# A sixth slot for the weight ring, and own-token units moved between steps, in a two-mixer backbone layer

## The chip, the cores and the metric

The kernel runs on all 8 cores of one Trainium2 chip. Each core computes the output of its own 32 of the 256 latent tokens and needs nothing from the others. The metric is device time in microseconds of the slowest core.

## The reference

One layer over 256 latent tokens and 256 context tokens of width 2048. Everything is fp32.

```
h   = rms_norm(x, norm_g) * (1 + scale) + shift          # shift, scale, gate from silu(c) @ w_ada + b_ada
(a_q, a_i, a_ff, a_fb, a_g, b_q, b_k, b_v, b_rf, b_rb, b_g, m_a, m_b) = split(h @ w_in)
# first mixer: 16 heads, keys and decays from a_ff and a_fb, raster order
o_a = bidirectional_scan(a_q, 1 - f_f, 1 - f_b, a_i, log f_f, log f_b, context states)
# second mixer: 4 heads of 256, decays from a rank-16 product, column-major order
o_b = bidirectional_scan(b_q / 16, b_k, b_k, b_v, lf_f, lf_b, context states)
o_a, o_b = rms_norm by head * gain * silu(a_g or b_g)
y   = sigmoid(m_a) * (o_a @ w_pa) + sigmoid(m_b) * (o_b @ w_pb)
out = rms_norm(x + gate * (y @ w_out), final_norm_g)
```

The scan is a gated linear recurrence: S_t = diag(f_t) S_{t-1} + k_t v_t', o_t = S_t' q_t.

## The kernel before, in words

**Weights as one stream.** All weights come as 256 loads of 128 x 2048 fp32 (1 MiB each), in the order of `STREAM`. There are two kinds. An "M" load is one of 216 own-token units: 2048 weight columns' part for 128 rows of the contraction, used by one set of narrow matmuls (32 token columns, fp32, eight instructions) of TensorE at L680, L665 ("bq") or L657 ("ai"). Units belong to groups, in the order mod0, mod1, bq, aq, bg, gate, mb, ag, ma, bv, pb, ai, pa, out (ma is cut in two around bv). A "K" load is one of 40 blocks of key columns; ScalarE makes its high part (`split_hi`, L986, in halves), VectorE the low part (`split_lo`, L1247), and TensorE multiplies the halves with the hidden tokens in three products (`key_half`, L852, L854, L855).

**Where loads go.** SyncE (SP) issues the stream in order (L541 to L561). Before each load it waits until the slot that the load takes is free: until unit j was used (L548), until the low split of block j was made (L550), and some others. `USED_UP` lists which use frees a slot for which load, `places()` turns it into a slot for each load. The ring has 5 slots (`RING`); at the end of the weighing steps a sixth place comes free (slot 14, the hidden sums' place), with the end of "bv" one more (slot 13), and late in the kernel some more.

**Steps.** After a head part (mod0, mod1, bq, and half of the second mixer's keys) TensorE goes through 40 steps (`K_STEPS`). In step k it does the key products of block k, then the units of `STEP_UNITS[k]`, then the side steps of `side_steps(k)`. Steps 0 to 7 have half a block, a new block every second step; from step 8 on there is a block in each step, with 384 token columns in even steps and 512 in odd ones. What the steps hold beside that:

- steps 0 to 10, the second mixer: "z", the decays' product (L772), "tp" and "pm", turned and permuted keys (L756, L762), "out", the scores outside the core's own half (L781), which needs the keys of VectorE's `outside_b` (L1369 to L1396). ScalarE makes the decays (L1107 to L1126), with GpSimd's addition in between (L604).
- steps 11 to 18: the second mixer's levels ("lev" 0 to 7), with buffers `q_all`, `k_lev_b` and `q_lev_b` in `b_state`. They are idle from then on.
- steps 21 to 26, the weighing steps: "g", in which hidden tiles are turned (L715), copied by ScalarE (L1170) and weighed with the scores (L724), three a step.
- from step 9 on VectorE makes one direction of a head of the first mixer a step (`head_a`, L1500 to L1531). The last two operations of the first one need the first mixer's queries in place (`queries_here`), which are turned two steps after the last "aq" unit's step ("aqT") and written by ScalarE (L1092).
- steps 33 to 38: the levels of twelve heads of the first mixer.

Each engine's work is written out in order, for all steps. ScalarE's order in its turn k is: the high splits of block k, the sigmoid of the keys of step k-1, a finished group's part, the side steps of step k-1. VectorE's is: the low splits, side steps, `head_a`, `outside_b`.

**How many units a step has** is `units_in(k)`: 3, and 4 in the weighing steps. Two of the 168 units ahead of "ai" are left for after step 39 (`LEFT`), where one follows each of the first levels of the last four heads. After that come the weighing of the first mixer (16 tiles, L700 to L705, with one "ai" unit each), "pa" and "out".

Of the kernel before, what the change touches and what calls it, by code (L numbers as in the profile page):

```python
# [41 lines left out]
B_TILES = B_HEADS * B_DK // P  # L42
# [8 lines left out]
UNIT = 2048  # L51
A_LEVELS = OWN.bit_length() - 1
B_LEVELS = HALF.bit_length() - 1
# [3 lines left out]
SPARE = 5  # L57
SPARE_SLOT = RING + LATE_RING

SUMS = 4  # L60
FF_L = SLOTS - MID
NB = B_TILES * HALF
# [20 lines left out]
LEV_STEP = OUT_STEP + B_TILES  # L83
UNPERM_STEP = LEV_STEP + B_LEVELS + 2
G_STEP = UNPERM_STEP + 1
G_PER_STEP = 3
G_STEPS = -(-KT // G_PER_STEP)


def units_in(k):  # L90

    return 4 if G_STEP <= k < G_STEP + G_STEPS else 3


STEP_UNITS, _u = [], M_HEAD
# [11 lines left out]
STREAM, USED_UP = [], []  # L107
# [7 lines left out]
for _k in range(K_STEPS):  # L115

    if _k < B_TILES and _k % 2:
        STREAM.append(("K", KEY_HALVES + (_k + 1) // 2))
    elif _k > B_TILES:
        STREAM.append(("K", _k))  # L120
    if _k < B_TILES and _k % 2 == 0:
        USED_UP.append((None, ("K", KEY_HALVES + _k // 2)))
    elif _k >= B_TILES:
        USED_UP.append((None, ("K", _k)))
    for _u in STEP_UNITS[_k]:
        STREAM.append(("M", _u))

        if _u == STEP_UNITS[-1][1]:
            USED_UP.append((RING, ("L", KT // 4 - 1)))
        USED_UP.append((None, ("M", _u)))  # L130

        if _u == LAST_UNIT["bv"]:
            USED_UP.append((SPARE_SLOT, ("M", _u)))
    if _k == G_STEP + G_STEPS - 1:
        USED_UP.append((SPARE_SLOT + 1, ("G", KT - 1)))
STREAM += [("M", i) for i in REST_UNITS]
# [2 lines left out]
AT = {what: n for n, what in enumerate(STREAM)}  # L139


def places():


    def m_units(name):
        return [("M", FIRST_UNIT[name] + i) for i in range(KT)]
    freed = [(slot, None) for slot in range(RING)] + USED_UP


    low = [(RING + i, ("L", 4 * i + 3)) for i in range(LATE_RING // 2)]  # L150
    scores = [(SPARE_SLOT + i, ("S", i == SPARE - 1)) for i in range(2, SPARE)]
    left = [(None, ("M", i)) for i in REST_UNITS[:LEFT]]
    freed += low[1:2] + left + scores + low[2:]

    for turn in range(KT + 2):
        if turn < KT and turn % 4 == 3:
            freed.append((RING + LATE_RING // 2 + turn // 4, ("T", turn)))
        if turn >= 2:
            freed.append((None, m_units("ai")[turn - 2]))
    freed += [(None, what) for what in m_units("pa") + m_units("out")]  # L160
    found, fills = [], [0] * (SPARE_SLOT + SPARE)
    for n in range(len(STREAM)):
        slot, what = freed[n]
        if slot is None:
            assert AT[what] < n
            slot = found[AT[what]][0]
        found.append((slot, fills[slot], what))
        fills[slot] += 1
    return found


PLACES = places()


def end_step(name):
# [118 lines left out]
def build_program():  # L294
# [27 lines left out]
    with ExitStack() as stack:  # L322
# [3 lines left out]
        def sem(name):  # L326
            return stack.enter_context(nc.semaphore(name))
# [79 lines left out]
        sc_a = region_a.take(TILES * CH).rearrange("p (t n) -> p t n", t=TILES)  # L407
# [14 lines left out]
        region_b = Carve(sb("b_state", [P, 7680]))  # L422
# [25 lines left out]

        region_a.at, region_b.at = a_mark, 2 * TILES * CH
        raw += [g_flat, region_b.tensor[:, UNIT:2 * UNIT], region_a.take(UNIT), region_b.take(UNIT),  # L450
                sc_a.rearrange("p t n -> p (t n)")]
        region_a.at += UNIT
        g_a = [region_a.take(CH)] + [region_b.take(CH) for _ in range(SUMS - 1)]


        consts, fold_here = sem("consts"), sem("fold_here")
        x_here, rows_here = [sem(f"x_here{t}") for t in range(TILES)], [sem(f"rows_here{i}") for i in range(4)]
        raw_here = [sem(f"raw_here{i}") for i in range(SPARE_SLOT + SPARE)]
        c_here, sc_ready, sc_hi_done, sc_done = sem("c_here"), sem("sc_ready"), sem("sc_hi_done"), sem("sc_done")
        memset_done, gk_zero, gk_here = sem("memset_done"), sem("gk_zero"), sem("gk_here")  # L460
        gk_hi_done, gk_split = sem("gk_hi_done"), sem("gk_split")
# [6 lines left out]
        m_used, m_read = sem("m_used"), [sem("m_read0"), sem("m_read1")]  # L468
        hi_done, lo_done, half_used = sem("hi_done"), sem("lo_done"), sem("half_used")
# [17 lines left out]
        def arrived(eng, what):  # L487
            slot, before, _ = PLACES[AT[what]]
            eng.wait_ge(raw_here[slot], 16 * (before + 1))
# [9 lines left out]
        def bank_filled(eng, key):  # L499
            bank, before = USE[key]  # L500
            eng.wait_ge(bank_done[bank], before + 1)
            return ps[bank]
# [38 lines left out]
        @block.sync  # L541
        def _(sp):
            for n, (slot, _, content) in enumerate(PLACES):
                if content is not None:

                    was, j = content
                    if was == "M":
                        sp.wait_ge(m_used, j + 1)  # L548
                    elif was == "K":
                        sp.wait_ge(lo_done, 2 * j + 2)  # L550
                    elif was == "G":
                        bank_filled(sp, ("gM", j))
                    elif was == "S":
                        sp.wait_ge(sc_done if j else sc_ready, 1)
                        if j:
                            sp.wait_ge(sc_low_done, TILES - 1)
                    elif was == "L":
                        sp.wait_ge(tail_sum, j + 1)
                    else:
                        bank_filled(sp, ("gaT", j))  # L560
                sp.dma_start(raw[slot][:, :], w_d[n]).then_inc(raw_here[slot], 16)  # L561
            for half in range(2):
                sp.wait_ge(out_ready, half + 1)
                at = slice(half * (CH // 2), (half + 1) * (CH // 2))
                sp.dma_start(out_d[:, at], m_tmp[:, at]).then_inc(out_saved, 16)
            sp.wait_ge(out_saved, 32)
# [63 lines left out]
        def _(pe):  # L630
            def group_unit(u):
# [20 lines left out]
                if name == "ai":  # L652
                    after_read(pe, ("gaM", kt))
                    for i in range(4):
                        for j in range(4):
                            head = 4 * j + i
                            mm = pe.matmul(bank[j * OWN:(j + 1) * OWN, i * P:(i + 1) * P],  # L657
                                           g_a[kt % SUMS][:, head * OWN:(head + 1) * OWN], w[:, head * P:(head + 1) * P],
                                           start=kt == 0 and i == 0, stop=kt == KT - 1, skip_group_check=True)
# [582 lines left out]
        def _(dve):  # L1242
# [16 lines left out]
            n = 2 * A_HEADS  # L1259
# [22 lines left out]
            for part in range(2):  # L1282
# [10 lines left out]
                for s in range(2):  # L1293
                    at = mod[:, 1, s, k0:k0 + KT // 2]
# [6 lines left out]
                for kt in range(k0, k0 + KT // 2):  # L1301
# [6 lines left out]
                    n = PARTS_EARLY + (kt - k0) // 2  # L1308
# [236 lines left out]
            def level_a(batch, i):  # L1545

                base, size = BATCHES[batch][0] * OWN, (BATCHES[batch][1] - BATCHES[batch][0]) * OWN
                dve.drain()
                if i == 0:
                    if batch:  # L1550
                        bank_filled(dve, ("alev", 0, A_LEVELS))
                    else:
                        dve.memset(tail_a, 1.0)
                    dve.tensor_tensor(k_lev_a[0][:, base:base + size], kA[:, base:base + size],
                                      kA[:, CH + base:CH + base + size], ALU.add).then_inc(alev_ready, 1)
                    return
                lv = i - 1
                s = 1 << lv
                n = size // (2 * s)
                if i >= 2:  # L1560
                    bank_filled(dve, ("alev", batch, i - 2))
                elif batch:
                    bank_filled(dve, ("alev", 0, A_LEVELS))
                q_out, k_out = q_lev_a[i % 2], k_lev_a[i % 2]
                dve.tensor_tensor(strided(q_out, base, pair_dims(s, n)), strided(qA, base, pair_dims(s, n)),
                                  strided(fA, base, pair_dims(s, n, CH)), ALU.mult)
                if lv == 0:
                    dve.tensor_copy(strided(k_out, base, pair_dims(s, n)),
                                    strided(kA, base, pair_dims(s, n, CH))).then_inc(alev_ready, 1)
                else:  # L1570
                    dve.tensor_tensor(strided(k_out, base, pair_dims(s, n)), strided(kA, base, pair_dims(s, n, CH)),
                                      strided(tail_a, base, pair_dims(s, n, CH)), ALU.mult).then_inc(alev_ready, 1)
                dve.drain()
                if lv < A_LEVELS - 1:
                    grow_a(base, size, lv)
# [85 lines left out]
            for k in range(K_STEPS + 1):  # L1661
# [5 lines left out]
                for step in before:  # L1667
                    kind, i = step[0], (step[1] if len(step) > 1 else None)
# [46 lines left out]
            def weighted_in(kt):  # L1715
                bank = bank_filled(dve, ("gaM", kt))
                if kt >= SUMS:

                    dve.wait_ge(m_used, FIRST_UNIT["ai"] + kt - SUMS + 1)
                dve.tensor_copy(g_a[kt % SUMS], bank[:, :]).then_inc(read_of(("gaM", kt)), 1)  # L1720

# [158 lines left out]
```

## Time and profile before

| | us |
|---|---|
| median of 2 runs | 913.63 (910.42 to 916.85) |
| profiled execution | 914.42 |
| its span, slowest core (core 4) | 912.5 |
| spans of the 8 cores | 897.6 to 912.5 |

The profiled execution's own time is its span and 1.9 us around it. A granted clock of 1 is 2.4 GHz for TensorE.

### The profile page before, as it was taken

To read this page: it belongs to the slowest core of one execution; us is meant where nothing else is said; L and a number is where in the kernel's file an instruction comes from. 1 tells how busy PE (TensorE), PEld (TensorE's weight loads), DVE (VectorE), ACT (ScalarE), POOL (GpSimd) and SP (SyncE) were. 2 spreads that over 40 slices of the span, in tenths; PEclk is the share of its full clock that TensorE was granted. 3 is DMA by queue.
4 is the path that set the end of the run, shared out by engine and by line. 5 is a ranking of instruction groups with operands and counts; after the bars stand their busy time and mean duration, and the time that the engine had idled before them with its cause. 6 is when DMAs were issued, how large, how long until landed. Compare 5 with 4: busy or idle time off the path is not lost.

```text
span 912.5 us, 15155 instructions; the slowest of 8 cores (897.6 to 912.5 us)
## 1 busy us (share of the span) xinstructions
PE 808.9 (89%) x5453; PEld 541.5 (59%) x5453; DVE 412.0 (45%) x944; ACT 256.2 (28%) x416; POOL 58.0 (6%) x64
## 2 busy tenths in 40 slices
PE   1486999888999999999989999999999997899774
PEld 0032556554576767587757777677787783677320
DVE  0205115236766868786344443434455556433000
ACT  2236125227677421212122222212322211111100
POOL 1000010202221100000000000000000003400000
PEclk9997999899998989889999999989989998999886
DMA  8999998998996988798889696998897798999995
GB/s 265 346 343 339 317 342 305 319 339 304 300 319 204 325 274 257 270 322 278 282 284 322 242 334 231 301 344 310 284 338 301 302 340 275 326 349 347 328 323 226
DMA packets 39208, 277.41 MB, mean 304 GB/s; under 512 B 4752, under 2 KB 5088, under 8 KB 5856
## 3 DMA queue, kind: packets, MB, share of 16 engines
q1 hardware_dynamic: 37152, 268.71, 86.0%
q0 software_dynamic: 1264, 3.53, 1.4%
q10 hardware_dynamic: 720, 4.21, 1.4%
q8 instruction: 45, 0.74, 0.3%
q14 instruction: 27, 0.22, 0.1%
HBM read 276.17 MB, written 0.26 MB: 303 GB/s over the span
## 4 chain that ended last, share of the span: by engine, by line
PE 58%; DMA 29%; DVE 4%; ACT 3%; issue 2%; DVEq 2%; ACTq 1%; SPq 1%; POOL 0%; POOLq 0%
DMA raw<-weights 26%; PE bank L680 12%; PE bank L852 12%; PE bank L855 11%; PE bank L854 11%; DMA raw_late<-weights 4%; PE bank L657 2%; PE bank L705 2%; PE bank L700 2%; PE bank L701 1%; PE bank L715 1%; ACT w_hi L986 1%; DVE w_lo L1247 1%; PE bank L826 1%; SPq L561 1%
## 5 line engine op out<-in xcount | busy, mean ns | idle before, releaser
L852 PE MATMUL bank<-h_hi,w_hi 128*128 128x512 f32 (+1 forms) x640 | 248.5, 388 | 8.5 <-DVE w_lo L1247 8.5
L855 PE MATMUL bank<-h_hi,w_lo 128*128 128x512 f32 (+1 forms) x640 | 243.8, 381 | 0.0
L854 PE MATMUL bank<-h_lo,w_hi 128*128 128x512 f32 (+1 forms) x640 | 243.4, 380 | 0.0
L1247 DVE TENSOR_TENSOR w_lo<-raw,w_hi 128x1024 fp32r<-128x1024 f32 x76 | 91.9, 1224 | 191.5 <-ACT w_hi L986 190.9
L986 ACT ACTIVATE w_hi<-raw 128x1024 fp32r<-128x1024 f32 x76 | 79.1, 1055 | 296.8 <-DMA raw<-weights 256.3
L852 PEld LDWEIGHTS bank<-h_hi,w_hi 128*128 128x128 f32 x640 | 126.9, 198 | 35.3 <-issue 20.6
L855 PEld LDWEIGHTS bank<-h_hi,w_lo 128*128 128x128 f32 x640 | 126.3, 197 | 16.1
L854 PEld LDWEIGHTS bank<-h_lo,w_hi 128*128 128x128 f32 x640 | 126.7, 198 | 14.7
L680 PE MATMUL bank<-raw,small 128*32 128x512 f32 x256 | 46.0, 810 | 46.1 <-DMA raw<-weights 34.9
L680 PE MATMUL bank<-raw,h_own 128*32 128x512 f32 x616 | 80.5, 650 | 3.8 <-DMA raw<-weights 3.8
L680 PEld LDWEIGHTS bank<-raw,small 128*32 128x32 f32 x256 | 6.9, 123 | 72.6 <-issue 72.6
L680 PEld LDWEIGHTS bank<-raw,h_own 128*32 128x32 f32 x616 | 17.4, 115 | 47.0 <-issue 47.0
L680 PE MATMUL bank<-raw,e_state 128*32 128x512 f32 x168 | 27.2, 754 | 5.8 <-DMA raw<-weights 4.0
L604 POOL TENSOR_TENSOR a_state<-a_state,b_state 128x512 f32<-128x512 f32 x16 | 21.0, 1332 | 115.2 <-ACT b_state L1118 115.2
L623 POOL TENSOR_TENSOR h_sum_a<-h_hi,h_lo 128x512 f32<-128x512 f32 x16 | 20.3, 1307 | 102.5 <-PE bank L855 85.2
L626 POOL DMA_DIRECT2D e_state<-rows x4 | 2.2, 540 | 377.0 <-DVEq L1629 175.0
L1215 ACT ACTIVATE w_hi<-bank 128x512 fp32r<-128x512 f32 x16 | 9.6, 597 | 58.3 <-PE bank L715 58.3
L1083 ACT ACTIVATE a_state<-bank 128x384 f32<-128x384 f32 (+1 forms) x32 | 17.4, 544 | 16.7 <-PE bank L855 11.5
L1712 DVE TENSOR_TENSOR w_lo<-bank,w_hi 128x512 fp32r<-128x512 f32 x16 | 11.1, 692 | 22.9 <-ACT w_hi L1215 22.6
L1530 DVE TENSOR_TENSOR a_state<-a_state 128x352 f32<-128x352 f32 (+1 forms) x32 | 19.8, 620 | 2.5
L680 PE MATMUL bank<-raw_late,e_state 128*32 128x512 f32 x104 | 16.6, 728 | 2.5 <-DMA raw_late<-weights 2.5
L705 PE MATMUL bank<-sc_lo,w_hi 128*128 128x512 f32 x64 | 18.4, 411 | 0.0
(259 smaller groups left out, 904.5 us busy)
## 6 DMA issues: line engine op xcount, KB each, us to landing
raw<-weights SPq DMA_DIRECT2D x211, 1024.0 KB, 10.9
b_state<-weights SPq DMA_DIRECT2D x21, 1024.0 KB, 12.2
raw_late<-weights SPq DMA_DIRECT2D x18, 1024.0 KB, 13.0
a_state<-weights SPq DMA_DIRECT2D x6, 1024.0 KB, 12.8
xs<-tokens ACTq DMA_DIRECT2D x4, 1024.0 KB, 24.2
e_state<-rows POOLq DMA_DIRECT2D x5, 256.0 KB, 8.2
e_state<-level_masks_b POOLq DMA_DIRECT2D x1, 448.0 KB, 7.6
b_state<-decay_weights POOLq DMA_DIRECT2D x6, 64.0 KB, 8.7
```

The costliest lines, as they stand in the source:

```text
L604: pool.tensor_tensor(fB[n % 2], fB[n % 2], zab[n % 2], ALU.add).then_inc(lf_ready, 1)
L623: pool.tensor_tensor(h_sum_a[:, kt, :], h_hi[:, kt, :].bitcast(F32), h_lo[:, kt, :].bitcast(F32), ALU.add).then_inc(tail_sum, 1)
L657: mm = pe.matmul(bank[j * OWN:(j + 1) * OWN, i * P:(i + 1) * P], g_a[kt % SUMS][:, head * OWN:(head + 1) * OWN], w[:, head * P:(head + 1) ...
L680: mm = pe.matmul(bank[j * OWN:(j + 1) * OWN, :], lhs, w[:, j * CH:(j + 1) * CH], start=kt == 0, stop=kt == KT - 1)
L700: pe.matmul(bank[:, :], hi, sc_hi[t], start=t == 0, stop=False)
L705: mm = pe.matmul(bank[:, :], hi, sc_lo[:, t, :], start=False, stop=t == TILES - 1)
L852: pe.matmul(dst, hi, h_hi[:, kt, first_slot:SLOTS], start=n < 2 * B_TILES and i == 0 or kt == 0, stop=False)
L854: pe.matmul(dst, hi, h_lo[:, kt, first_slot:SLOTS], start=False, stop=False)
L855: mm = pe.matmul(dst, lo, h_hi[:, kt, first_slot:SLOTS], start=False, stop=n < 2 * B_TILES and i == KT // 2 - 1 or kt == KT - 1)
L986: act.activation(w_hi[half][:, :], w[:, half * (UNIT // 2):(half + 1) * (UNIT // 2)], ACT.Copy).then_inc(hi_done, 1)
L1247: dve.tensor_tensor(w_lo[half][:, :], raw[slot][:, half * (UNIT // 2):(half + 1) * (UNIT // 2)], w_hi[half][:, :].bitcast(F32), ALU.subtra ...
L1530: dve.tensor_tensor(e[:, 0:o0], e[:, 0:o0], k[:, 0:o0], ALU.mult).then_inc(kk_read, 1)
```

## The change

It does four things. Units: steps 1, 3, 5, 6 and 7 get 2 in place of 3, the weighing steps 5 in place of 4; `LEFT` becomes 1. All later units move to other steps with it: "aq" ends in step 6 (before 5), "bg" in 12 (10), "gate" in 17 (15), "mb" in 22 (21), "ma" in 34 (35); "ag" and "bv" end where they did. A slot: 2048 columns of `b_state` from 5376 on, over the idle level buffers, are slot 18 (`WIDE`). Its first load (number 116, in step 18's part of the stream) waits for the last level's matmuls; its last is the one of unit 12 of "bv", used in step 31. `places()` then skips the places it would free. A wait: VectorE waits for that last use ahead of the first level of the first mixer, in step 33, since those levels' buffers lie there too.

```diff
+WIDE = SPARE_SLOT + SPARE
+WIDE_AT, WIDE_END = 5376, 30
 def units_in(k):
-    return 4 if G_STEP <= k < G_STEP + G_STEPS else 3
+    if k < B_TILES:
+        return 3 if k in (0, 2, 4) else 2
+    return 5 if G_STEP <= k < G_STEP + G_STEPS else 3
...
+    if _k == LEV_STEP + B_LEVELS:
+        USED_UP.append((WIDE, ("V", B_LEVELS)))
...
-    found, fills = [], [0] * (SPARE_SLOT + SPARE)
-    for n in range(len(STREAM)):
-        slot, what = freed[n]
+    found, fills = [], [0] * (WIDE + 1)
+    for slot, what in freed:
+        if len(found) == len(STREAM):
+            break
         if slot is None:
-            assert AT[what] < n
+            assert AT[what] < len(found)
             slot = found[AT[what]][0]
+            if slot == WIDE and AT[what] >= AT[("K", WIDE_END)]:
+                continue
         found.append((slot, fills[slot], what))
...
+WIDE_LAST = [STREAM[n] for n, (slot, _, _) in enumerate(PLACES) if slot == WIDE][-1]
...
-                sc_a.rearrange("p t n -> p (t n)")]
+                sc_a.rearrange("p t n -> p (t n)"), region_b.tensor[:, WIDE_AT:WIDE_AT + UNIT]]
...
                         sp.wait_ge(lo_done, 2 * j + 2)
+                    elif was == "V":
+                        bank_filled(sp, ("lev", j))
...
                         dve.memset(tail_a, 1.0)
+
+                        kind, at = WIDE_LAST
+                        if kind == "M":
+                            dve.wait_ge(m_used, at + 1)
+                        else:
+                            dve.wait_ge(lo_done, 2 * at + 2)
```

## Rows read from the trace of the kernel before

**Rows 1.** The page: span and busy shares, then the span in 40 slices.
```profile
span 912.5 us, 15155 instructions; the slowest of 8 cores (897.6 to 912.5 us)
...
PE 808.9 (89%) x5453; PEld 541.5 (59%) x5453; DVE 412.0 (45%) x944; ACT 256.2 (28%) x416; POOL 58.0 (6%) x64
...
PEclk9997999899998989889999999989989998999886
DMA  8999998998996988798889696998897798999995
```
**Rows 2.** The page, chain that ended last, by engine.
```profile
...
PE 58%; DMA 29%; DVE 4%; ACT 3%; issue 2%; DVEq 2%; ACTq 1%; SPq 1%; POOL 0%; POOLq 0%
```
**Rows 3.** Span and mean granted clock by core.
```profile
...
core 4: 912.5 us, clock 0.919
```
**Rows 4.** Stretches: length, busy PE, PEld, DVE, ACT, POOL; PEclk, DMA share, GB/s.
```profile
...
178.80:217.00 38.20, 32.18 (x188) 19.30 (x187) 16.57 (x38) 16.50 (x29) 2.50 (x2) 0.98 1.00 342
217.00:264.80 47.80, 46.86 (x297) 27.75 (x294) 33.70 (x111) 33.73 (x67) 10.16 (x8) 0.95 0.92 301
264.80:311.50 46.70, 44.83 (x296) 32.87 (x295) 35.93 (x105) 32.20 (x54) 9.40 (x8) 0.92 0.80 259
311.50:462.00 150.50, 145.12 (x940) 107.33 (x938) 102.57 (x199) 28.98 (x41) 1.07 (x2) 0.90 0.85 286
462.00:576.70 114.70, 110.08 (x718) 81.92 (x718) 52.21 (x120) 28.08 (x43) 0.54 (x1) 0.96 0.80 281
576.70:744.70 168.00, 168.00 (x1105) 126.61 (x1102) 83.68 (x189) 40.23 (x56) 0.54 (x1) 0.92 0.88 311
```
**Rows 5.** Waits of TensorE, 163 to 264.8 us: total, times, longest.
```profile
...
PE bank L781 <- DVE b_state L1396: 4.4, 2, 3.4
PE bank L680 <- DMA raw<-weights: 3.8, 2, 2.6
PE bank L852 <- DVE w_lo L1247: 3.2, 1, 3.2
```
**Rows 6.** Waits of TensorE, 264.8 to 462 us.
```profile
...
PE bank L852 <- DVE w_lo L1247: 3.3, 3, 1.8
PE bank L781 <- DVE b_state L1396: 1.9, 1, 1.9
```
**Rows 7.** Waits of TensorE, 462 to 576.7 us.
```profile
...
PE bank L715 <- ACT b_state L1170: 3.3, 3, 1.2
PE bank L852 <- DVE w_lo L1247: 2.1, 1, 2.1
PE bank L724 <- ACT b_state L1170: 1.3, 1, 1.3
```
**Rows 8.** Groups of instructions by line, 217 to 264.8 us.
```profile
...
L680 PE MATMUL bank<-raw,h_own 128*32 128x512 f32 x96 | 13.1, 653 | 0.0
```
**Rows 9.** Groups of instructions by line, 462 to 576.7 us.
```profile
...
L680 PE MATMUL bank<-raw,h_own 128*32 128x512 f32 x192 | 24.1, 648 | 0.0
```
**Rows 10.** Chain that ended last in order of time: start, us, what.
```profile
...
190.21 10.96 DMA raw<-weights
...
517.05 15.19 DMA raw<-weights
...
870.51 33.17 DMA raw_late<-weights
```
**Rows 11.** Timeline of ScalarE, steps 8 and 9.
```profile
...
269.92 0.60 ACT L1092 ACTIVATE small<-bank 128x512 f32<-128x512 f32 x1 [0.24 <-issue]
...
287.60 0.39 ACT L1148 ACTIVATE b_state<-bank 128x256 f32<-128x256 f32 x1 [0.19 <-issue]
```
**Rows 12.** Timeline of VectorE, steps 9 and 10.
```profile
...
283.92 1.28 DVE L1531 TENSOR_TENSOR a_state<-small,a_state 128x32 f32<-128x32 f32 x1
...
286.36 0.42 DVE L1369 TENSOR_TENSOR_SCAN b_state<-b_state,cols 128x128 f32<-128x128 f32 x1
...
292.39 2.36 DVE L1247 TENSOR_TENSOR w_lo<-raw,w_hi 128x1024 fp32r<-128x1024 f32 x2
```

More of the change, by code:

```diff
@@ L160, in places @@
     freed += [(None, what) for what in m_units("pa") + m_units("out")]
-    found, fills = [], [0] * (SPARE_SLOT + SPARE)
-    for n in range(len(STREAM)):
-        slot, what = freed[n]
+    found, fills = [], [0] * (WIDE + 1)
+    for slot, what in freed:
+        if len(found) == len(STREAM):
+            break
         if slot is None:
-            assert AT[what] < n
+            assert AT[what] < len(found)
             slot = found[AT[what]][0]
+            if slot == WIDE and AT[what] >= AT[("K", WIDE_END)]:
+                continue
         found.append((slot, fills[slot], what))
         fills[slot] += 1
+    assert len(found) == len(STREAM)
     return found
 PLACES = places()
+WIDE_LAST = [STREAM[n] for n, (slot, _, _) in enumerate(PLACES) if slot == WIDE][-1]
 def end_step(name):
@@ L457, in build_program @@
         x_here, rows_here = [sem(f"x_here{t}") for t in range(TILES)], [sem(f"rows_here{i}") for i in range(4)]
-        raw_here = [sem(f"raw_here{i}") for i in range(SPARE_SLOT + SPARE)]
+        raw_here = [sem(f"raw_here{i}") for i in range(WIDE + 1)]
         c_here, sc_ready, sc_hi_done, sc_done = sem("c_here"), sem("sc_ready"), sem("sc_hi_done"), sem("sc_done")
```

## The prediction

> **What bounds the kernel now.** I read the page first. TensorE is busy for 89% of the span and the DMA slices stand at 8 or 9 tenths almost throughout [rows 1], so neither has room for much, and the chain that ended last runs over both, 58% TensorE and 29% DMA [rows 2]. The cores' spans differ by 15 us; core 4 is the slowest, with a mean granted clock of 0.919 [rows 3], and all that follows is read from it. The program has 40 steps. I laid stretches over them [rows 4]: steps 1 to 3, 4 to 7, 8 to 10, 11 to 20, the weighing steps 21 to 26, and 27 to 39. The reader is to see two things. TensorE's busy time is nearly the whole of each stretch but the first. The DMA share is 1.00 in steps 1 to 3 and 0.92 in steps 4 to 7, and only 0.80 in the weighing steps. So the early steps have too many loads for their length, and the weighing steps have queue time left over: 20% of 114.7 us, some 23 us.
>
> Then the waits of TensorE, which say what a better distribution could save. In steps 0 to 7 they are 4.4 us on VectorE's outside keys (L781), 3.8 us on loads (L680) and 3.2 us on a key split (L852) [rows 5]; in steps 8 to 20 they are 3.3 us on key splits and 1.9 us on L781 [rows 6]; in the weighing steps 3.3 and 1.3 us on ScalarE's copies of the turned hidden tiles, and 2.1 us on a key split [rows 7]. From step 27 to step 38 there is none: TensorE is busy for 168.00 of 168.00 us [rows 4]. All removable waits together are some 19 us of 912.5, which is the most that this change can find.
>
> **The change, part by part.** The same 216 units and 256 loads remain; the sum is over what moves.
>
> (1) Five units leave steps 1, 3, 5, 6 and 7, and six join steps 21 to 26; one fewer is left for the last levels. The early units cost 13.1 us for 96 matmuls, eight to a unit, so 1.09 us each [rows 8]; five are 5.5 us. The late ones cost 24.1 us for 192 matmuls, 1.0 us each [rows 9]; six are 6.0 us. Nothing lies beside a unit on TensorE, so both are on the path where TensorE sets the pace.
>
> (2) Do steps 1 to 7 give all of it back, and their waits too? Step 1 loses its third unit, and with it the longer of the two waits for a load, 2.6 us of the 3.8 [rows 5]. But TensorE then comes sooner to the first outside scores at L781 and waits there. That wait hangs on the key load that landed at 201.17 us [rows 10]: ScalarE splits it before it makes the first decays, and VectorE's outside keys come behind those. This load stands one place earlier in the new stream. In this stretch the queue was full and moved 342 GB/s [rows 4], a 1.049 MB load in 3.07 us; so the first outside scores, and step 4 with them, come 3.1 us sooner, not the 2 x 1.09 + 2.6 = 4.8 us that TensorE alone would give by then. In steps 5 to 7, one unit fewer each, ScalarE, GpSimd and VectorE hand one head part after another along: four steps took 47.8 us, 11.95 each, in which ScalarE was busy 33.73 us [rows 4], 8.4 a step, with its waits on GpSimd and drains between. I credit 0.8 us of 1.09 in each, 2.4 us. Sum of steps 1 to 7: -5.5 us (bounds: -3.1, if the hand-over sets the pace, and -12.5, if the waits of rows 5 go as well, but for 3.2 and 1.2 us of step 0, which is unchanged). Of this nothing is net gain: 5.5 us of units left.
>
> (3) A step moved that the description does not speak of: the first mixer's queries ("aq") now end in step 6, not 5, so their turn is in step 8, not 7. ScalarE writes them behind the decays of step 8. Before they were written at 269.92 us [rows 11], well ahead of the first head in VectorE's step 9, whose last two operations need them. Now the write follows the copy that started at 287.60 us [rows 11], so it ends near 288.8 us. VectorE is in order: it had finished this head's scores at 285.2 us and began the outside keys at 286.36 [rows 12]; it will instead wait to 288.8, do the two operations, and begin near 290.5, some 4.1 us later. Queued behind are the outside keys of this step and the two low splits that TensorE's step 10 needs (from 292.39 us [rows 12]). TensorE has about 2 us of slack there and less at the next L781, where it waits 1.9 us already [rows 6]. I take +2.3 us (bounds 0 and +4.1).
>
> (4) The sixth slot enters behind the last level of the second mixer, at load 116. Its wait stands in SP's queue ahead of the loads behind it, that of keys 21 among them; the level's matmuls come right behind the units whose slots SP awaits anyway, so I cost it at nothing; without that cover the 2.1 us wait would double. The extra slot lets a load start while before all slots were full, and keys 21 are issued behind the second unit of step 19 and not the third, with one load fewer ahead. The 2.1 us wait for the split in step 21 [rows 7] goes: -2.1 us (bounds 0, and -5.4 if the 3.3 us of rows 6 went too; their structure is unchanged).
>
> (5) Steps 21 to 26: +6.0 us of units. The waits there: the key load took 15.19 us from issue to landing, four loads ahead of it [rows 10], and ScalarE's copies stand behind its split. With five ahead it takes 3.1 us more, while the step grows by 1.0: 2.1 us later in a step before which the queue had stood idle, and no later where it still runs from the step before. Only the shorter, 384-column steps wait at all, three of them. Half of 2.1 on some, a shortened wait on others: +0.8 us (bounds -4.6, all waits of L715 and L724 gone, and +13, below).
>
> (6) The new wait of VectorE ahead of the first level of the first mixer is for a unit used in step 31 and asked for in step 33, some 25 us later at 168.0/13 us a step: nothing. One unit fewer at the last levels: those are set by VectorE, I take -0.3 us of the 1.0. At the end the last load waits for slots that the next to last product frees, and takes 33.17 us of queue [rows 10]; a stream one load further on saves little of it, -0.6 us (bounds 0 and -3.1, a whole load).
>
> Sum: -5.5 + 2.3 - 2.1 + 6.0 + 0.8 - 0.9 = +0.6 us. The profiled execution took 914.42 us (912.5 of span and 1.9 around it): 915.0. It lay 0.8 us above the median of the two runs, 913.63, so against that I predict 914 us.
>
> **A rule of the Trainium skill.** The queue's idle time comes back in every weighing step, 20% of the stretch [rows 4]. The Trainium skill (Perfetto Trace Analysis, "Optimization Strategy") says that a gap which repeats on the engine that ought to be saturated can mean too few buffers. By that rule the sixth slot should pay the whole 20%, 22.9 us, and the time would be 891 us. The trace bears it out only for the queue: TensorE is busy 110.08 of 114.70 us there, and an idle queue beside a busy TensorE costs nothing. What the rule would bring is the first rival.
>
> **Rivals.** *A, the waits go.* If the slot and the lighter early steps let every key load land in time, the waits of rows 5 to 7 go, but for the 4.4 us of step 0: 11.4 - 4.4 + 5.2 + 6.7 = 18.9 us, less 0.5 us of dearer units: 896 us; a half of it would be 905. For it: ScalarE's long waits are for loads. Against it: L781 hangs on a chain of engines, and (3) lengthens it. Chance 0.15, mostly near the half.
> *B, the weighing steps become DMA bound; slower.* They must now carry 36 loads, 37.8 MB. If the queue can't go above its pace there, 281 GB/s [rows 4], because the key slot still frees only once a step, they take 134.4 us and not 114.7: +19.7 in place of 6.8, and the time is 927 us; with (3) at its upper bound 929. It decides when the key load lands later than the end of its step's units. For it: the pace in that stretch has never been higher. Against it: 342 GB/s in steps 1 to 3 would do 37.8 MB in 110.5 us, and the new slot fills just the idle part. Chance 0.12.
> *C, the clock.* In the fully busy steps the granted clock is 0.90 to 0.92, in the weighing steps 0.96 [rows 4]. If denser weighing steps ran at 0.90, their 121 us of work would take 8 us more: 922 us. Chance 0.08.
> *D, the slot goes unused in effect* (SP is in order, and it waits for the same units): (4) is 0 and (5) has +2.1 us in three steps, 6.3 in place of 0.8: 922 us. Chance 0.05.
>
> **How the numbers follow.** The likeliest case has 0.60, 914 us, with 909 to 919 of its own. The range takes in the half of A and all but the end of B: 903 to 925. A measurement tells about 2% from no change here, 18 us: faster means under 895, slower over 932. Only the whole of A comes near the one, only B with more mishaps the other: 0.04 faster, 0.93 within, 0.03 slower.
>
> **What the profile after would show.** Right: waits on L680 in steps 0 to 7 down to about 1.2 us, those on L781 not smaller; a wait of VectorE at the e-times-k operation (the queries) of the first head, some 4 us; no wait of step 21's keys; the weighing steps at about 121 us and a DMA share of 0.90 or more; steps 27 to 38 as before, 168 us. The prediction is wrong if L781 waits vanish, if the weighing steps stay near 115 us or pass 128, or if the steps from 27 on change length.

## The result, and the profile after

The changed kernel is slower: 925.32 us, median of 11 runs, against 916.69 us for the kernel before, median of 10 runs on the same chip. The ratio is 1.0101 (95% interval 1.0071 to 1.0132), some 9 us. In a few executions one die ran at a lower clock and the time was some per cent longer; every ratio and interval here leaves these out, the medians do not. The forecast was 914 us with a range of 903 to 925. The change cost some 9 us where +0.6 was forecast, and the time lies 0.3 us outside the range. That it lies outside at all is partly chance: the forecast started from 913.63 us for the kernel before, which took 916.69 us in these runs. The step that failed does not hang on that.

The page of the changed kernel, beside [rows 1]:

```profile
span 926.8 us, 15156 instructions; the slowest of 8 cores (907.3 to 926.8 us)
...
PE 818.1 (88%) x5453; PEld 549.8 (59%) x5453; DVE 411.2 (44%) x944; ACT 256.1 (28%) x416; POOL 57.4 (6%) x64
...
PEclk9997998898999888888999889889989988999895
DMA  8999999996757798879999888998797978899995
```

This profiled execution took 928.36 us. TensorE has as many matmuls as before (x5453), yet it is busy for 818.1 us against 808.9 [rows 1]: the same work took more time. PEclk has 17 digits of 8 where [rows 1] has 10, and core 4's mean clock went from 0.919 [rows 3] to 0.905:

```profile
core 4: 926.8 us, clock 0.905
```

The same six stretches of core 4 as in [rows 4], laid over the steps anew (length, busy PE, PEld, DVE, ACT, POOL, then PEclk, DMA share and GB/s):

```profile
179.50:215.10 35.60, 30.76 (x173) 19.04 (x172) 16.91 (x38) 17.19 (x30) 2.50 (x2) 0.94 0.97 338
215.10:261.10 46.00, 43.92 (x270) 27.54 (x267) 32.80 (x110) 33.12 (x65) 10.14 (x8) 0.95 0.62 227
261.10:309.80 48.70, 45.04 (x301) 33.76 (x297) 36.35 (x106) 32.47 (x54) 8.73 (x8) 0.93 0.76 259
309.80:457.60 147.80, 147.03 (x941) 109.58 (x938) 102.53 (x199) 29.32 (x41) 1.08 (x2) 0.88 0.84 286
457.60:588.10 130.50, 122.13 (x768) 87.79 (x765) 51.74 (x122) 27.81 (x42) 0.54 (x1) 0.90 0.90 300
588.10:760.80 172.70, 172.70 (x1106) 128.03 (x1103) 83.28 (x188) 40.21 (x56) 0.54 (x1) 0.90 0.87 299
```

Against [rows 4]: steps 1 to 3 are 2.6 us shorter, 4 to 7 are 1.8, 8 to 10 are 2.0 longer, 11 to 20 are 2.7 shorter. Up to step 21 core 4 is 4.4 us ahead. Then the weighing steps take 130.50 us and not 114.70: 15.8 more for six units of about 1 us. Steps 27 to 38, in which no step's contents changed, take 172.70 and not 168.00. The DMA share of the weighing steps did go from 0.80 to 0.90, as forecast.

One core is one sample, so I read the same boundaries from the traces of all eight cores and averaged (worked out, us a core):

```
steps               1-3    4-7    8-10   11-20   21-26   27-38
before              38.8   48.7   45.9   146.6   112.5   168.3
after               36.1   45.7   48.6   146.2   125.1   169.9
difference          -2.7   -2.9   +2.6    -0.4   +12.6    +1.6
TensorE idle, after-before, steps 21-26: 6.7 - 3.9 = +2.8
```

Their sum is +10.8; the part ahead of step 1 gives 0.4 back and the part behind step 38 gives 1.0, and the mean span went from 905.7 to 915.1. The weighing steps alone lose more than the whole kernel does.

What TensorE waited for on core 4, for [rows 5] (only from 179.5 us on, without step 0), [rows 6] and [rows 7]:

```profile
PE bank L797 <- DVE b_state L1412: 5.6, 4, 3.5
PE bank L778 <- ACT b_state L1164: 0.8, 1, 0.8
PE bank L696 <- DMA raw<-weights: 0.5, 1, 0.5
...
PE bank L797 <- DVE b_state L1412: 3.2, 1, 3.2
PE bank L868 <- DVE w_lo L1263: 1.2, 3, 0.5
...
PE bank L731 <- ACT b_state L1186: 5.3, 3, 2.5
PE bank L740 <- ACT b_state L1186: 3.1, 1, 3.1
```

Lines stand some 16 further down in the changed file: L696 is the units' L680, L797 the outside scores' L781, L868 the key products' L852, L731 and L740 the weighing's L715 and L724, L1186 ScalarE's copy of the turned tiles. Three readings of the forecast are there to see. The 2.6 us wait for a load in step 1 is 0.5. The waits at L797 are not smaller but larger. The 2.1 us wait of step 21 for its keys is gone. What grew is the wait on ScalarE's copies, 8.4 us for 4.6 in [rows 7]. The chain of the weighing steps tells what the copies wait for (start, us, what):

```profile
...
517.75 18.49 DMA raw<-weights
536.53 1.85 ACTq L1092
538.57 0.49 ACT a_state L1099
539.35 0.61 ACT b_state L1186
540.09 1.04 PE bank L731 x4
541.13 1.71 PE bank L740 x8
542.84 0.85 PE bank L731 x4
543.69 0.89 PE bank L740 x8
...
562.41 18.75 DMA raw<-weights
```

SP issues the key load of step 25 at 517.75, last of the six that it sends from 513.12 on. It lands 18.49 us later, where the one of [rows 10] took 15.19. ScalarE, in order, makes the high split, the key sigmoid and only then the first copy; TensorE, done with its units, waits. What this costs is told in the experiments.

### The profile page after: what moved, and what is told of

Same layout as the page of the kernel before. It is cut to its first block, busy times and chain, and to the rows that moved or that the text cites. A ratio compares the mean times of both kernels' runs of the same rounds, so it can differ in the third digit from the quotient of the medians.

```text
span 926.8 us, 15156 instructions; the slowest of 8 cores (907.3 to 926.8 us)
## 1 busy us (share of the span) xinstructions
PE 818.1 (88%) x5453; PEld 549.8 (59%) x5453; DVE 411.2 (44%) x944; ACT 256.1 (28%) x416; POOL 57.4 (6%) x64
## 4 chain that ended last, share of the span: by engine, by line
PE 55%; DMA 28%; DVE 5%; ACT 4%; issue 3%; DVEq 2%; ACTq 2%; SPq 1%; POOL 1%; POOLq 0%
DMA raw<-weights 25%; PE bank L696 11%; PE bank L868 11%; PE bank L870 11%; PE bank L871 11%; DMA raw_late<-weights 3%; PE bank L673 2%; PE bank L721 2%; PE bank L716 1%; PE bank L717 1%; PE bank L731 1%; ACT w_hi L1002 1%; DVE w_lo L1263 1%; PE bank L842 1%; PE bank L740 1%
## 5 line engine op out<-in xcount | busy, mean ns | idle before, releaser
L868 PE MATMUL bank<-h_hi,w_hi 128*128 128x512 f32 (+1 forms) x640 | 251.5, 393 | 4.4 <-DVE w_lo L1263 4.4
L870 PE MATMUL bank<-h_lo,w_hi 128*128 128x512 f32 (+1 forms) x640 | 246.0, 384 | 0.0
L1263 DVE TENSOR_TENSOR w_lo<-raw,w_hi 128x1024 fp32r<-128x1024 f32 x74 | 89.4, 1224 | 199.8 <-ACT w_hi L1002 199.6
L1002 ACT ACTIVATE w_hi<-raw 128x1024 fp32r<-128x1024 f32 x74 | 76.9, 1055 | 300.1 <-DMA raw<-weights 204.9
L868 PEld LDWEIGHTS bank<-h_hi,w_hi 128*128 128x128 f32 x640 | 128.4, 201 | 32.3 <-issue 17.0
L696 PE MATMUL bank<-raw,small 128*32 128x512 f32 x256 | 43.3, 769 | 49.4 <-DMA raw<-weights 38.6
L696 PE MATMUL bank<-raw,h_own 128*32 128x512 f32 x576 | 78.1, 658 | 2.1 <-DMA raw<-weights 2.1
L696 PEld LDWEIGHTS bank<-raw,small 128*32 128x32 f32 x256 | 6.9, 121 | 74.7 <-issue 74.6
L696 PEld LDWEIGHTS bank<-raw,h_own 128*32 128x32 f32 x576 | 16.6, 116 | 43.1 <-issue 43.1
L696 PE MATMUL bank<-raw,e_state 128*32 128x512 f32 x160 | 24.1, 695 | 3.9 <-DMA raw<-weights 2.9
L740 PE MATMUL bank<-small,b_state 128*128 128x128 f32 x128 | 19.0, 297 | 3.1 <-ACT b_state L1186 3.1
L740 PEld LDWEIGHTS bank<-small,b_state 128*128 128x128 f32 x128 | 17.7, 214 | 3.3 <-issue 3.3
## 6 DMA issues: line engine op xcount, KB each, us to landing
b_state<-weights SPq DMA_DIRECT2D x30, 1024.0 KB, 10.9
```

The source lines that it names most:

```text
L696: mm = pe.matmul(bank[j * OWN:(j + 1) * OWN, :], lhs, w[:, j * CH:(j + 1) * CH], start=kt == 0, stop=kt == KT - 1)
L740: mm = pe.matmul(bank[:, 0:P], hT[kt % 2][:, t * P:(t + 1) * P], sc_b[:, t, :], start=t == 0, stop=t == TILES - 1)
L868: pe.matmul(dst, hi, h_hi[:, kt, first_slot:SLOTS], start=n < 2 * B_TILES and i == 0 or kt == 0, stop=False)
L870: pe.matmul(dst, hi, h_lo[:, kt, first_slot:SLOTS], start=False, stop=False)
L1002: act.activation(w_hi[half][:, :], w[:, half * (UNIT // 2):(half + 1) * (UNIT // 2)], ACT.Copy).then_inc(hi_done, 1)
L1263: dve.tensor_tensor(w_lo[half][:, :], raw[slot][:, half * (UNIT // 2):(half + 1) * (UNIT // 2)], w_hi[half][:, :].bitcast(F32), ALU.subtra ...
```

## Experiments

The chip of the result is called chip 1 here. Three more were used, one for each group of runs, and each timed the kernel before beside the variants: its median was 899.95 us on chip 2, 898.31 on chip 3 and 899.18 on chip 4. All three grant a higher clock than chip 1 did (before, core 4: 0.957 on chip 3, not 0.919), so times are not compared across chips, only ratios. Stretches of the kernel before were traced on chips 1 and 3 alone; where a stretch of chip 2 or 4 stands beside one of chip 3, the text says so. Idle time here is the time inside a stretch in which TensorE is not busy, a mean of the eight cores unless a core is named. The expectations call theories by letters. K: the key load leaves behind too many loads, lands late, and everything behind it waits. U: the extra units' matmuls are the cost, through the clock. Q: a fuller queue and the sixth slot cost something themselves.

**The slot without the units.** `units_in` of before, all else of the change.

```diff
-    if k < B_TILES:
-        return 3 if k in (0, 2, 4) else 2
-    return 5 if G_STEP <= k < G_STEP + G_STEPS else 3
+    return 4 if G_STEP <= k < G_STEP + G_STEPS else 3
```

> The sixth slot of the change, with the units of the kernel before (3 a step, 4 in the weighing steps). Theory U (the own-token units that came into the weighing steps cost their own time and lower the granted clock there): nothing of that is here, so 0 to -3 us against before (ratio 0.997 to 1.000), the weighing steps (mean of the cores) at 112 us or less, clock there about 0.966. Rival Q (it is the fuller DMA queue that costs, by way of the clock or of shared bandwidth): 1 to 5 us slower than before, clock in the weighing steps 0.95 or lower.

Ratio 0.9928 (0.9902 to 0.9954), 6.5 us: the slot by itself makes the kernel faster, by more than either theory allowed. Q falls.

**The units without the slot.** The same edit the other way round, in the kernel before.

> The units moved as in the change, with five slots and no sixth. Theory U: as slow as the change or slower, +8 to +13 us against before, weighing steps at 125 us or more, because six loads a step must go through five slots and key loads land later. Rival Q: better than the change, +3 to +7 us, since the queue has its gaps again.

Ratio 1.046 (1.043 to 1.0489), some 39 us, by far the largest effect in the study and far beyond the +8 to +13 us expected. The slowest core's weighing steps, and what TensorE waited for in them:

```profile
456.80:613.80 157.00, 122.55 (x766) 93.57 (x766) 52.38 (x122) 27.84 (x43) 0.54 (x1) 0.88 0.69 251
...
PE bank L717 <- ACT b_state L1172: 29.2, 5, 6.7
PE bank L726 <- ACT b_state L1172: 5.2, 1, 5.2
...
```

One of these waits, from TensorE's timeline (in brackets the idle time before, and its releaser), and the windows around it:

```profile
532.56 1.09 PE L717 MATMUL bank<-ident_s,b_state 128*128 128x128 f32 x4 [5.98 <-ACT b_state L1172]
...
523.00:531.80 8.80, 3.58 (x32) 1.75 (x24) 1.92 (x2) 2.60 (x3) 0.00 (x0) 1.00 0.90 280
531.80:538.60 6.80, 6.04 (x28) 6.07 (x29) 1.44 (x5) 2.07 (x4) 0.00 (x0) 0.50 0.98 389
```

With five slots and five units a step, the DMA share falls to 0.69 although there are more loads, since SP waits for slots, and the copies are waited for 34.4 us. The windows show a second price. From 523.00 TensorE was busy for 3.58 of 8.80 us; then the granted clock was 0.50, the lower level of 1.2 GHz, for 6.80 us. So a long wait is paid as idle time and again, in part, as slow matmuls behind it.

**More matmuls without more loads.** The kernel before, with the second unit of each weighing step multiplied twice; its products are then counted twice in the sums.

```diff
+TWICE = [STEP_UNITS[k][1] for k in range(G_STEP, G_STEP + G_STEPS)]
...
+                    if u in TWICE:
+                        for j in range(4):
+                            mm = pe.matmul(bank[j * OWN:(j + 1) * OWN, :], h_own[:, kt, :], w[:, j * CH:(j + 1) * CH],
+                                           start=False, stop=False)
```

> The kernel before, but one unit's matmuls in each weighing step are made twice (the sum that they add to is then another one; no load is added). Theory U: the added matmuls cost 6 us of their own and some 4 to 5 us by the clock, so +10 to +12 us against before, weighing steps at 122 to 124 us, clock there 0.92 to 0.94. Rival Q: the loads are those of before, so only +6 us, clock unchanged at about 0.966.

Ratio 0.9999 (0.9973 to 1.0026). 48 narrow matmuls more, as many as the change adds to those steps, and no time; both theories expected 6 us or more. The mean stretch is 113.7 us with 1.9 idle on chip 2, and 112.0 with 4.7 idle for the kernel before on chip 3: 5.2 us more of matmuls, over half of them in place of waits.

**Fewer matmuls with the same loads.** The changed kernel, with only the first of the four column blocks of one unit a weighing step; the other three are left out of the sums.

```diff
+THIN = [STEP_UNITS[k][3] for k in range(G_STEP, G_STEP + G_STEPS)]
...
-                    for j in range(4):
+                    for j in range(1 if u in THIN else 4):
```

> The kernel after, but one unit of each weighing step makes one of its four matmuls (three quarters of the token rows of six units are left out), while its load stays. Theory U: most of a unit's power goes, and perhaps its time: 3 to 9 us faster than after, clock in the weighing steps back to 0.94 or more. Rival Q: the queue is as in after, so the clock stays at 0.92 and the time falls only by what the left-out matmuls occupied.

Ratio 1.0131 (1.0101 to 1.0161), not below the 1.0115 of the changed kernel on chip 3. But this edit takes no time from TensorE, which its expectation overlooked. TensorE's timeline in a weighing step, two whole units and then a thinned one with a whole one:

```profile
478.60 1.92 PE L697 MATMUL bank<-raw,h_own 128*32 128x512 f32 x16
...
481.20 1.88 PE L697 MATMUL bank<-raw,h_own 128*32 128x512 f32 x10
```

16 matmuls take 1.92 us and 10 take 1.88, since the four of a unit start within 0.02 us of each other and run side by side. So the run says nothing on the units' time, only on the other half of U, that the power of their matmuls lowers the clock: with three quarters of a unit's matmuls gone the loss is as large. Together with the run before, which added matmuls and lost nothing, that half of U falls on these chips. What is left of the change in these steps is the loads.

**Both kernels as they are, on one chip.** The kernel before had one run with a profile.

> The kernel before, for its profile on the chip of this call. Theory K (TensorE waits in the weighing steps because ScalarE's copies stand behind the split of a key load that lands late): where the clock is near 1 the weighing steps take some 113 us (mean of the cores) with 6 to 9 us of TensorE waits, into which the doubled matmuls of the last call went. Theory U (power of the units): waits of 5 us or less there, and a clock below 0.97.

> The kernel after, on the chip of this call. Theory K: +8 to +14 us against before also with a clock near 1, weighing steps at 124 to 128 us with 10 us or more of TensorE waits. Theory U: with a clock near 1 nothing is left of the loss but the units' own time, weighing steps at 119 us with waits of 6 us or less, +1 to +3 us in all.

896.7 us for the kernel before; for the changed one 910.49 us, ratio 1.0115 (1.0072 to 1.0157). A loss as large as on chip 1, 1.0101, is there again, at a clock near 1; K had said +8 to +14 us and U +1 to +3. The weighing steps of core 6, the slowest of both, first the kernel before and its waits:

```profile
459.50:569.20 109.70, 106.03 (x718) 80.24 (x718) 52.18 (x120) 28.10 (x43) 0.54 (x1) 1.00 0.80 288
...
PE bank L715 <- ACT b_state L1170: 3.5, 3, 1.3
PE bank L852 <- DVE w_lo L1247: 1.5, 1, 1.5
```

The changed kernel there, and its waits:

```profile
450.10:578.60 128.50, 116.94 (x765) 87.25 (x765) 52.41 (x122) 27.89 (x43) 0.54 (x1) 0.94 0.92 306
...
PE bank L731 <- ACT b_state L1186: 6.4, 3, 2.8
PE bank L740 <- ACT b_state L1186: 4.5, 1, 4.5
```

One of these waits close up, from TensorE's timeline and in windows around it:

```profile
465.64 0.66 PE L731 MATMUL bank<-ident_s,b_state 128*128 128x128 f32 x4
469.12 1.09 PE L731 MATMUL bank<-ident_s,b_state 128*128 128x128 f32 x4 [2.83 <-ACT b_state L1186]
470.00 1.92 PE L740 MATMUL bank<-small,b_state 128*128 128x128 f32 x8
```

```profile
463.50:468.30 4.80, 2.79 (x28) 0.82 (x18) 1.79 (x2) 2.60 (x3) 0.00 (x0) 1.00 0.97 278
468.30:475.10 6.80, 5.98 (x27) 6.01 (x28) 1.22 (x4) 2.07 (x4) 0.00 (x0) 0.50 0.99 314
475.10:480.00 4.90, 4.90 (x30) 4.90 (x30) 4.68 (x14) 0.00 (x0) 0.00 (x0) 1.00 0.97 344
```

After a wait of 2.83 us the same four turns take 1.09 us where they took 0.66, and 6.80 us go by at 1.2 GHz. The Trainium skill (TensorE: Matmul & The Clock Gate, Part 1) names 4/8 and 8/8 of full speed as the two states of the clock gate, the half when the array has been idle; these windows agree, 0.50 and 1.00.

Here the account of the weighing steps closes to 0.4 us. Averages over the eight cores, from the same boundaries as above (us a core; "busy at 0.50" is the time in which TensorE was busy at that clock, and half of it counts as lost):

```
                        length   idle   busy at 0.50   units' matmuls
before                   112.0    4.65           2.9   4 a step
changed                  126.2   10.34          10.2   5 a step
difference               +14.2   +5.69          +7.3   6 x 0.87 = +5.2
accounted: 5.7 + 7.3/2 + 5.2 = 14.6
```

(0.87 us is the distance of one unit to the next in TensorE's timeline at a clock of 1.) Of 14.2 us only 5.2 are units. Idle time is 5.7, and the slow matmuls behind it 3.7.

**The first mixer's queries one step earlier.**

```diff
-    if k == end_step("aq") + 2:
+    if k == end_step("aq") + 1:
```

> The kernel after, with the first mixer's queries turned one step after their last unit and not two, so in step 7 as before. If the lengthening of steps 8 to 10 by 2.7 us comes from VectorE's wait for these queries, it goes: 2 to 3 us faster than after, steps 8 to 10 back at 46 us, the wait at the first head's last operations gone. Rival: those steps are longer because TensorE comes early to the outside scores and VectorE's chain sets the pace; then they stay at 48 us or more and nothing is gained.

Ratio 1.0069 (1.003 to 1.0107), and VectorE's wait for the queries is gone. Steps 8 to 10 took 45.4 us a core against 48.5 of the changed kernel and 45.6 of the one before, 3.1 us less, and the wait at the outside scores on core 6 (steps 8 to 10) fell from the first of these rows, the changed kernel, to the second, this one:

```profile
PE bank L797 <- DVE b_state L1412: 6.1, 3, 3.8
...
```

```profile
PE bank L797 <- DVE b_state L1412: 2.8, 1, 2.8
```

**The next key load ahead of the last three units.** In the stream alone; the steps keep their units.

```diff
+AHEAD = range(G_STEP, G_STEP + G_STEPS)
...
-    elif _k > B_TILES:
+    elif _k > B_TILES and _k - 1 not in AHEAD:
         STREAM.append(("K", _k))
...
     for _u in STEP_UNITS[_k]:
+        if _k in AHEAD and _u == STEP_UNITS[_k][-3]:
+            STREAM.append(("K", _k + 1))
         STREAM.append(("M", _u))
```

> The kernel after, but in the weighing steps the next step's key load stands ahead of the last three units of the step in the stream, not behind them. Theory K: key loads land some 9 us sooner in a step, TensorE's waits in the weighing steps fall from 10 us or more to 3 or less, and the time by 6 to 9 us against after. Rival B (36 loads are too many for these steps whatever their order): the waits move to the units (L696 on DMA), weighing steps stay at 124 us or more, time within 2 us of after. Theory U: within 2 us of after, no waits on loads at the units.

Ratio 1.0038 (1.0001 to 1.0076). The weighing steps of core 6:

```profile
447.70:572.20 124.50, 114.39 (x769) 82.24 (x766) 52.51 (x120) 28.51 (x43) 0.54 (x1) 0.99 0.92 311
...
PE bank L699 <- DMA raw<-weights: 4.6, 5, 2.0
PE bank L699 <- DMA b_state<-weights: 4.5, 3, 2.3
PE bank L734 <- ACT b_state L1189: 0.8, 1, 0.8
```

The wait on the copies is 0.8 us where it was 10.9. Not all of that is gained, since now the units wait for their own loads (L699, the units' line here), 9.1 us on this core. That was rival B's sign, and K's "3 or less" did not come. But these waits are short and many, and the clock stays at 0.99. Mean over the cores: 119.9 us for 126.2, with 6.9 us idle for 10.3 and 1.7 us at 0.50 for 11.6. K holds, for 6.3 us of the 14.2; the other 7.9, of which the units' matmuls are 5.2, stay.

**Both edits together.**

> The kernel after with both edits: the head aq turned in the step after its last unit, and the next step's key load put ahead of the last three of a weighing step's units in the stream. Theory K (late key loads and their waits are most of the loss of the weighing steps, the aq turn one step later is the loss of steps 8 to 10): the two gains add, -3 us in steps 8 to 10 and -6 us in steps 21 to 26 against the kernel after, so about 9 us below it, which is the time before: ratio to the kernel before 0.998 to 1.004. TensorE's idle time in steps 21 to 26 about 7 us a core. Rival (the two edits share a cause, or the earlier key load only moves the wait into the units): ratio 1.007 or more.

Ratio 0.9984 (0.9951 to 1.0018): the loss is gone, and the gains add. Steps 8 to 10 are at 44.9 us a core, the weighing steps at 120.3. So the change with its two accidents mended makes no difference. That does not make the moved units free, as the slot's gain is in it too; the next run, on the same chip, prices them.

**The slot and the early key loads, with the units of before; and the slot alone once more.**

> The sixth slot with the units of the kernel before, and the key loads of the weighing steps ahead of the last three units. Theory K: with four units a weighing step the slot alone already has the key load there in time (TensorE idle 2.8 us a core in those steps), so the earlier load adds nothing: the ratio to the kernel before is that of the slot alone, 0.991 to 0.995. Rival (a key load that leaves earlier still takes waits away): 0.988 or less. Rival (a unit's load is pushed back by it and the units wait): 0.997 or more.

> The sixth slot alone, with the units of the kernel before, on the chip of this call: the gain of the slot is a thing of the kernel and not of the one chip on which it was first timed, so 0.990 to 0.996 again. If the chip of this call holds the granted clock lower in steps 21 to 26, the gain shrinks to under 0.4 per cent, since less of the time there is waiting for loads.

On chip 4 0.9873 (0.9806 to 0.9941) with the early keys and 0.9904 (0.987 to 0.9938) without. The slot's gain repeats on another chip. The first ratio is one that the expectation gave to its rival, but the two intervals overlap, so the times don't tell the versions apart; the weighing steps do by a little, 107.3 us a core against 109.4, with 1.2 us idle against 2.8. Their slowest cores, with the early keys first:

```profile
452.30:559.60 107.30, 106.08 (x721) 80.31 (x718) 52.29 (x120) 28.58 (x43) 0.54 (x1) 1.00 0.89 303
...
PE bank L732 <- ACT b_state L1187: 1.1, 1, 1.1
```

```profile
453.30:564.10 110.80, 107.52 (x720) 81.84 (x717) 51.64 (x120) 27.95 (x42) 0.54 (x1) 0.98 0.86 292
...
PE bank L729 <- ACT b_state L1184: 2.9, 2, 2.0
```

Both beat the kernel before with its 899.18 us; the lower is the slot, early key loads and no unit moved, 890.34 us. Beside the run with both edits, 897.93 us, it differs by the moved units alone (the queries are turned in step 7 in both). They cost some 7 us: steps 1 to 7 take 81.6 us a core with them and 86.7 without, the weighing steps 120.3 (6.8 idle) and 107.3 (1.2 idle). So six more units with their loads cost these steps 13 us, of which some 5 are matmuls, even when the copies are waited for 0.8 us.

## Why the prediction was wrong

- *Parts (1) and (2), the early steps, -5.5 us.* Right: -5.6 on the mean of the cores, -4.4 on core 4. The load wait of step 1 shrank, and the outside scores were waited for longer in its place, as written.
- *Part (3), the queries that move, +2.3.* Right in mechanism and nearly in size: +2.6 on chip 1, and on chip 3 turning them a step earlier gives back 3.1. VectorE's wait for them was given as some 4 us and is 5.62; ScalarE wrote them at 283.73:

```profile
284.43 0.53 DVE L1546 TENSOR_TENSOR a_state<-a_state 128x352 f32<-128x352 f32 x1 [5.62 <-ACT small L1108]
```

- *Part (4), the slot, -2.1.* The wait for step 21's keys went as said. Too little credit all the same: without the units the slot is worth 0.7% and 1.0% in two measurements, 6.5 and 8.6 us. The weighing steps have 2.2 and 2.8 us idle with it (4.7 in the kernel before on chip 3), and steps 11 to 20 take 137.5 and 138.2 us (140.3). That is still far from the 22.9 us of idle queue. Under the moved units it is worth more (1.046 without, 1.0115 with it, on two chips).
- *Part (5), the weighing steps, +6.8: the step that failed.* Measured is +12.6 (mean) and +15.8 on core 4. Its first term, six units for 6 us, stands (5.2 at a clock of 1). Its second, +0.8 for the waits, was mis-sized, and the clock had no term in the sum. That the key load takes 3.1 us more was right (18.49 and 18.75 us against 15.19). But I let only half of the resulting 2.1 us reach TensorE; the mean idle time grew by 2.8 on chip 1 and by 5.7 on chip 3. The bound of +13 was B's and had this case in it. And I priced a wait by its idle time alone: more matmuls ran at 1.2 GHz behind the waits, which cost 1.0 us on chip 1 and 3.7 on chip 3. On chip 1 a further 4.7 us went to matmuls at a clock of 0.81, whose cause is open (below).
- *Part (6).* The new wait of VectorE cost nothing. The last part gained 1.0 for 0.9. That steps 27 to 38 keep their length is right on chip 3 (159.0 and 159.1 us) and wrong on core 4 of chip 1 (+4.7; mean +1.6), at a clock of 0.90 for 0.92. This and weighing steps beyond 128 us were two of the forecast's own signs of being wrong.
- *Two readings that changed nothing.* 576.7 to 744.7 us is steps 27 to 38, twelve steps of 14.0 us, where the forecast divides 168.0 by 13. And of the four waits of [rows 7] on the copies one, at 478.99 us, lies in step 21, which is a long step; not only the short ones wait.
- *The rivals.* B, the weighing steps slower for their loads, with 134.4 us and 927, is nearest in its outcome: 130.5 and 925. Its condition was met in part. The key load of step 25, issued at 517.75 us, landed 18.49 us later, at 536.24, just as TensorE ended the units of step 24, so the split and the copies behind it were late by their whole length; in the steps between, the load landed ahead of the units' end. Its mechanism was not the pace: the queue went to 300 GB/s and to 306 on the other chip, not 281. One load's place in the order was, for 6.3 of 14.2 us on chip 3; with that mended the units wait for their own loads, so B's fuller queue is a part of it. C, the clock at 0.90, is what core 4's row shows too, and its 8 us were the right size on that core. B and C had 0.20 together; a late key load also brings matmuls at 0.50, so they go together in part, and the range should have reached beyond 925. A was half there: the slot could have paid, had no unit moved. D fell.

**What stays open.** Chip 1 also shows a level between the two, on core 4 of the changed kernel:

```profile
485.70:496.00 10.30, 8.82 (x61) 4.27 (x59) 2.65 (x3) 3.38 (x5) 0.00 (x0) 0.81 0.96 340
496.00:506.90 10.90, 10.45 (x68) 8.83 (x69) 6.24 (x18) 1.78 (x4) 0.02 (x1) 1.00 1.00 298
```

In the weighing steps a core was at 0.81 for 16 us on average before, and for 43 us after; TensorE was busy for 25 of the 27 us more, which lose 4.7. With idle +2.8, 0.50 some +1.0 and units +5.2 this makes 13.7, for 12.6 measured. So on that chip the 0.81 level had much of the place that the longer waits had on chip 3, and that the two chips' ratios agree, 1.0101 and 1.0115, is in part luck. Over the whole kernel a core was at 0.81 for 207 us before and 233 after, so all of the increase lies in the weighing steps. The Trainium skill (TensorE: Matmul & The Clock Gate, Part 1) has this level, 13/16, as a limiter that acts once three cores of a die run dense matmuls. The profiles of the other three chips, with eight cores as dense, never show it in these steps. Whether the moved units bring it about is argued, not shown: no experiment ran on a chip that has it.

## What to carry to other kernels

When loads go out in one ordered queue, a step's critical load (here the keys, on which two other engines work before TensorE can go on) pays for every load ahead of it. Moving it ahead of three of them gave back 6.3 of 14.2 us; the rest stayed, as the added loads still had to pass. Price long waits of TensorE above their length, since matmuls at the lower clock follow them: in the weighing steps here the loss by the 0.50 clock was 0.3 to 0.6 of the idle time that came with it. Check what a run that leaves work out really takes away; three of four matmuls left out saved no time here. And test a two-part change in parts: the buffer alone was worth 0.7 to 1%, and the moved work took it all and as much again.

## What the runs showed that was not expected

A 2.83 us wait was followed by 6.80 us at a granted clock of 0.50, while several short waits with a like sum (9.1 us, the longest 2.3) left the mean at 0.99. 48 more matmuls in 112 us cost no measurable time, 0.9999 (0.9973 to 1.0026). One matmul of a unit takes as long as all four: 10 matmuls took 1.88 us where 16 took 1.92. And one more unit a step in a full ring cost 4.6%, for 1.0 us of matmuls each.
